# One wait fewer ahead of the gathers of a paged cache, in the decode attention of a two-layer hybrid decoder

### Which function is being tuned?

```python
ckv_past = cache_ckv[l, page_table].reshape(bs, n_past, KV_RANK)      # 8 x 4096 x 256
kr_past = cache_krope[l, page_table].reshape(bs, n_past, ROPE_DIM)    # 8 x 4096 x 32

def _sample_attention(ckv_past, kr_past, q_lat, q_rope, ckv_new, kr_new):
    s_past = jnp.einsum('bqhr,bkr->bhqk', q_lat, ckv_past) + jnp.einsum('bqhd,bkd->bhqk', q_rope, kr_past)
    s_new = ...                                   # causal, over the 8 new tokens
    p = jax.nn.softmax(jnp.concatenate([s_past * ATTN_SCALE, s_new], axis=-1), axis=-1)
    return jnp.einsum('bhqk,bkr->bqhr', p[..., :n_past], ckv_past) + ...
```

### What does the change do?

One line of GpSimd's stream goes: the second of the two waits ahead of gather n, for n = 5 to 15. The wait for the slot's last reader stays.

```diff
                 if n >= RING:
                     pool.wait_ge(s_pv, n - RING + 1)
-                    pool.wait_ge(s_sc[1], n - RING + 3)
                 gather(pool, m, n)
```

### What did one profiled run look like?

One profiled execution on the slowest core, in us unless ns is written; L12 is line 12 of the kernel. 1 busy time (PEld: TensorE's weight loads), 2 busy tenths in 40 slices (PEclk: granted clock), 3 DMA queues, 4 the chain that ended last, 5 costly groups with the idle time before them and its releaser, 6 DMA issues. The chain is left out here.

```text
span 2323.7 us, 55675 instructions
## 1 busy us (share of the span) xinstructions
PE 2120.4 (91%) x24578; PEld 1389.5 (60%) x24578; DVE 1075.9 (46%) x2577; ACT 675.0 (29%) x1847; POOL 231.0 (10%) x225
## 2 busy tenths in 40 slices
PE   8999989997999989999989999798979999899997
PEld 4556567775566556654445565677755665566543
DVE  2150056674566447643322500566745664477433
ACT  1310044443454422210013200344424554222100
POOL 0000000000000023301100000000000000233021
PEclk9999989887999989999999999899969999799999
DMA  5102000000000345642111020100000003456321
GB/s 190 45 1 81 16 23 4 3 4 22 1 1 1 82 173 193 225 184 73 60 57 45 1 81 0 39 4 4 4 22 1 1 1 82 173 205 224 132 73 66
DMA packets 49843, 150.85 MB, mean 65 GB/s; under 512 B 15106, under 2 KB 19458, under 8 KB 40132
## 3 DMA queue, kind: packets, MB, share of 16 engines
q1 hardware_dynamic: 37316, 71.79, 9.4%
q0 software_dynamic: 12288, 75.51, 8.9%
HBM read 129.70 MB, written 12.86 MB: 61 GB/s over the span
## 5 line engine op out<-in xcount | busy, mean ns | idle before, releaser
L372 PE MATMUL psum<-work 128*128 128x368 f32 (+1 forms) x1632 | 514.2, 478 | 8.9 <-DMA work<-w_z 6.6
L372 PEld LDWEIGHTS psum<-work 128*128 128x128 f32 (+1 forms) x1632 | 308.4, 189 | 213.2 <-issue 27.8
L2182 PE MATMUL psum<-work,mixed 128*128 128x512 f32 (+1 forms) x576 | 251.5, 598 | 1.6 <-PEq L1853 1.6
L2182 PEld LDWEIGHTS psum<-work,mixed 128*128 128x128 f32 (+1 forms) x576 | 107.3, 187 | 139.4 <-issue 139.4
L2050 DVE STREAM_TRANSPOSE work<-work 128x1024 f32<-128x1024 f32 x128 | 150.5, 1214 | 0.4 <-issue 0.3
L1625 ACT ACTIVATE work<-psum,work 128x128 f32<-128x128 f32 (+8 forms) x130 | 97.9, 753 | 158.6 <-DVE work L1728 155.8
L1509 PE MATMUL psum<-work 96*128 96x512 f32 (+3 forms) x384 | 139.6, 498 | 3.7 <-ACT work L1625 2.1
L1793 POOL DMA_INDIRECT work<-cache_ckv,pages x64 | 60.8, 950 | 689.1 <-PE psum L1459 386.5
L1954 PE MATMUL psum<-work,ckv 128*64 128x256 f32 x1024 | 117.9, 383 | 0.7 <-ACT ckv L2009 0.7
L1923 PE MATMUL psum<-work,ub 32*64 32x256 f32 x2048 | 93.3, 398 | 25.1 <-issue 24.3
L1509 PEld LDWEIGHTS psum<-work 96*128 96x128 f32 x384 | 68.4, 192 | 62.4 <-issue 45.8
(11 more groups left out here) (260 smaller groups left out, 3231.2 us busy)
## 6 DMA issues: line engine op xcount, KB each, us to landing
work<-w_z SPq DMA_DIRECT2D x4, 2560.0 KB, 11.3
work<-w_out SPq DMA_DIRECT2D x4, 2048.0 KB, 10.8
xres<-work SPq DMA_DIRECT2D x16, 512.0 KB, 2.9
work<-xT SPq DMA_DIRECT2D x4, 1104.0 KB, 8.7
work<-x_tok SPq DMA_DIRECT2D x8, 512.0 KB, 4.2
work<-xres SPq DMA_DIRECT2D x8, 512.0 KB, 4.4
work<-w_z SPq DMA_DIRECT2D x1, 2304.0 KB, 12.2
o_ckv<-ckv SPq DMA_DIRECT2D x2, 1104.0 KB, 10.2
```

What stands on the lines that cost most here:

```text
L372: return nc.tensor.matmul(zb[i % 2][n][rows, 0:G], z_weights(m, g)[:, k, lo:lo + Z_W[i]], xT[:, k, span(n)], start=k == 0, stop=k == DK - 1)
L2182: last = nc.tensor.matmul(yb[t % 2][half][0:n, :], m.mixed[:, k, lo:lo + n], wo[half][:, k, :], start=k == 0, stop=k == DK - 1)
```

### How long did it take before?

| | |
|---|---|
| median of 3 runs | 2327.16 us (2325.37 to 2332.15) |
| the profiled execution | 2325.51 us, of which the span of its instructions is 2323.7 us |
| TensorE (PE) busy | 2120.4 us, 91% |
| VectorE (DVE), ScalarE (ACT), GpSimd (POOL) busy | 46%, 29%, 10% |
| mean granted clock of TensorE | 0.94 |
| gathers (queue 0) | 75.51 MB, 8.9% of 16 DMA engines' time |
| DMA in the stages of the sample block | 82 to 225 GB/s, elsewhere mostly under 90 |

### Did it help?

Run time went up by 3.3%.

Without the wait the kernel takes 2404.46 us (median of 10 runs, 2391.01 to 2414.81), against 2325.70 us before (10 runs, 2323.37 to 2332.15). The ratio is 1.0328, with an interval of 1.0302 to 1.0353. The profiled execution took 2401.18 us, its span 2399.4.

The account below looks back on a forecast made before the run. TensorE, busy for 91% of the span, was taken as the bound. 22 gathered iterations at 13.2 instead of 10.34 us add 63 us to 2325.5, making 2388; with 1.65 us for the median, 2390 us, range 2328 to 2425.

Parts of the forecast that it names:

- The hold keeps its distance from the issue: Sample block: TensorE's stall in the scores ends 5.7 us after the gather's first issue, wherever that issue falls.
- The gather would be issued 0.8 us after a turn begins: Sample block, from unit 5 on: the weighing's end releases the gather, with the same 0.7 us delay as before.
- An iteration without loss of clock takes 11.9 us: Gathered iterations: 8.73 us plus 3.05 lost in the scores and 0.12 for final steps; +34 us over 22 iterations.
- The mean of three gives the clock its share: Gathered iterations: mean of 11.9, 12.37 and 15.34 us is 13.2, as the clock falls in some; 63 us in all.
- much slower: Gathered iterations: clock falls in every one and stays low over the weighing, 15.3 us each, 2437 us; chance 0.06.
- The block's ends: Sample block's ends: gathered iterations stay 11 a layer, those after the last gather take 8.7 us; 1.3 us left out.
- The sign in L1923: Scores: two or more "issue" stalls an iteration; L1923's busy and idle time together up by some 60 us.
- The rival "same time": Scores: one stall, about 1.6 us an iteration, while any gather is in flight; time stays 2327 us; chance 0.11.
- The rule of the Trainium skill: Whole kernel: DMA never contends with compute engines, TensorE waits for nobody, so the gather's phase is free; 2327 us.
- The rival "faster": Sample block: the hold's strong part falls on the weighing, iterations drop to 8.73 us; 35 us less, 2292 us; chance 0.09.

Follow-up runs that it names:

- e6: Changed kernel, units 5 to 15 fetching only the rope rows, two indirect DMAs of 128 KB instead of four issues: 2308.60 us, ratio 0.9942 to the kernel before.
- e7: Changed kernel, units 5 to 15 fetching only the latent rows, two indirect DMAs of 1 MB: 2306.64 us, ratio 0.9927 to the kernel before.
- e10: Changed kernel with both caches side by side in memory, two issues a unit instead of four, same bytes: 2275.00 us, ratio 0.9863 to the kernel before.
- e8: Changed kernel, units 5 to 15 fetched by four plain loads on SyncE's queue, same bytes and releasing weighing: 2300.10 us, ratio 0.9909 to the kernel before.
- e3: Changed kernel with gather n waiting for one weighing later, that of unit n-4: 2388.78 us, ratio 1.0318 to the kernel before.
- e4: Kernel before, its second wait moved to the exponentials of unit n-3, so gathers issue just ahead of the turn: 2384.55 us, ratio 1.0309.
- e1: Kernel before, its second wait moved to the first half of unit n-3's scores, so gathers issue mid-scores: 2387.86 us, ratio 1.0291.
- e2: Kernel before, its second wait moved to the scores of unit n-2, same phase one iteration later: 2312.72 us, ratio 0.9990.
- e11: Changed kernel with four GpSimd memsets into the slot replacing the four gathers of units 5 to 15: 2290.62 us, ratio 0.9898 to the kernel before.
- e9: Kernel before, both waits kept, with both caches side by side, two issues a unit instead of four: 2283.25 us, ratio 0.9892.
- e12: Side by side caches, two issues a unit, gather n waiting for unit n-3's running maximum instead of its scores: 2285.39 us, ratio 0.9898 to the kernel before.
- e5: Changed kernel issuing no gathers for units 5 to 15, which use rows already in their slots: 2284.48 us, ratio 0.9850 to the kernel before.

### Why the prediction held, and where it was off

The forecast was 2390 us, slower. 2404 us is 0.6% above it and inside the range. The change itself was forecast at 63 us and measured at 79 (2404.46 less 2325.70), since both of its terms were too small, as follows.

**The hold keeps its distance from the issue.** It does: 5.69 us (906.55 less 900.86) and 5.68 (2133.21 less 2127.53), as in the kernel before. But all these gathers have four issues, and the distance is rather to the last of them. With two issues it is over sooner (e6, e7, e10). And the start of the block in the kernel before has twelve issues in a row, from 835.74 on. The last of them, and TensorE's restart in the scores of unit 0:

```profile
849.50 0.95 POOL L1794 DMA_INDIRECT work<-cache_kr,pages  x1 [0.30 <-issue]
```

```profile
851.98 3.09 PE L1923 MATMUL psum<-work,ub 32*64 32x256 f32 x34 [0.82 <-issue]
```

That is 2.5 us behind the last issue and 16.2 behind the first. For gathers of four issues the two ways of counting give the same, so the price didn't suffer.

**The gather would be issued 0.8 us after a turn begins.** It was 0.36. I had taken the 0.7 us between reduce and gather, but the wait for the weighing passes sooner, as the rows of gather 4 had it (0.34). The price was taken from those rows, so nothing hung on it.

**An iteration without loss of clock takes 11.9 us.** It took 12.4. I had counted only what was lost from the first matmul of L1923 to the restart in the earlier trace rows. In the iteration at 2127.18 the 128 matmuls take 7.27 us (2128.69 to 2135.96) against 3.61 in the quiet one at 1048.28. Of these 3.66 us 0.4 lie behind the restart, and the part ahead of it was 0.2 larger than the 3.05. The term was 34 us and should have been 45.

**The mean of three gives the clock its share.** This share was a guess, and too low. The clock fell in 19 of 22 iterations, whose mean is 14.2 us; the three others took 12.38 to 12.42. The mean of all is 13.98 and not 13.2. The clock's share was put at 29 us and is 35. One of the three in that mean, the 12.37, had itself begun at the low clock, so that the mean came this near is luck. In the first layer the mean clock of the eleven iterations is 0.86, in the second 0.91, where it had been 1.00. The 15.3 us of the "much slower" case came twice.

**The block's ends.** The iterations after the last gather were to take 8.7 us. They take 9.07, 8.87 and 8.72 in the first layer and 9.08, 10.11 and 8.71 in the second; the 10.11 holds a stop of 0.78 us in the scores while w_out is loaded. I had left out 1.3 us for what else moves; it was 2.1, and in the kernel's favour. The loads of w_out now stand in an iteration of 9.07 us at 233 GB/s and with the clock at 1.00, which already said what e8 showed, that plain traffic doesn't hold.

**The sign in L1923.** Its busy and idle time together were to rise by some 60 us. The first half alone rose by 61.9, both halves by 85.3.

**The rival "same time"** is out. The scores have as a rule two stalls, with few matmuls between them, where they had one, and e3 and e4 show that the loss goes with the phase. The rule of the Trainium skill that stood beside it (SBUF — State Buffer, Who interferes with whom: TensorE and ScalarE wait for nobody) doesn't describe what these runs measure. With four indirect DMAs being issued TensorE's report in e1 is 4.5 us late. For plain loads the trace of e8 agrees with it as far as the reports go (64 matmuls in 1.93 us under the loads).

**The rival "faster"** is out as well. Its condition, a hold that begins later than 4.4 us after the issue, isn't met: the 39th matmul had ended 3.5 us after it and the next came at 4.3. Its idea is false too. It took a hold under the weighing for free. e1 tried that and lost 2.9%, because the late report of the scores lies on the chain to the next turn. My forecast had the same gap: it told of late reports and then counted only TensorE's own stalls. It came out near since in the kernel after TensorE's own stalls are what costs: VectorE's reduce starts at once behind the scores there (911.16).

### What carries over to other kernels?

A wait that seems to delay a prefetch for nothing may be what keeps its issue away from work that suffers from it. Before it goes, look at which point of the bottleneck engine's iteration the transfer would then be issued, and search the trace for a transfer that already is, as gather 4 was here. Count indirect DMAs by their number and not by their bytes, join them where the data can lie side by side, above all where many are issued in a row, and put them where neither dense small matmuls nor a short chain from TensorE to another engine crosses them.

### What the chip showed that I had not expected

- The hold acts on reports. In e1 the scores run at full pace and their reader starts 4.5 us late.
- Small and large indirect DMAs cost the same (e6 and e7: 9.6 us an iteration at 31 and at 231 GB/s). In the kernel after, from the first matmul of the scores to the restart 60 matmuls get through in 5.0 us (2128.20 to 2133.21), 12 a microsecond. The quiet scores make 35, a weighing 9. That a weighing under a hold loses nothing in the kernel before fits a limit between the two, but that is only argued. What GpSimd's issues and TensorE's reports share in the chip stays open; no run here tells.
- A stall can call up the low clock, which adds to its price: 5.4 us instead of 3.7 for four issues, and 4.1 us for the stop of 1.75 us in e8 (12.84 less 8.7). e1, e3 and e4 and the kernel after have a mean clock of 0.84 to 0.94 from 903 to 945, and e2, e6, e7, e8, e10 and e11 have 1.00.
- TensorE stops for 0.2 to 2.6 us at fixed places of its program, some 127 matmuls or a multiple of that apart, while a transfer is in flight (e8, e9, e12, and e5 under the load of w_out), and no such stop is seen in e5 without one. That its next block of instructions comes late is the likely cause, not a shown one.
